# Chunked DeltaNet scan: the chunk inverse by a Horner series of block products, token-major keys by way of DRAM, and another order of the work in a round

## What was changed

The inverse of the 64x64 matrix is now computed from the inverted 16x16 blocks D by one product of the blocks off the diagonal (off) and three terms, T <- D - X T, each a product of full 64x64 matrices with a subtraction on VectorE behind it. This takes the place of x4, t4, u4, x5 and u5. The keys are turned as whole 128x128 tiles during the projections, copied out by ScalarE, written to DRAM (`kt_d`), and loaded token-major for each round; kt in the round goes. The order in a round becomes: r, qs, decays of the chunk 6 ahead, term 2, off of the next chunk, vn, term 0 of the next chunk, av and kv, grams, v's tokens and term 1 of the next chunk. VectorE adds to the state ahead of making the decayed matrices; the base inversion has its pieces at other places; and the loop has one turn fewer.

```diff
-        BASE_AT = {(-1, 2): [(1, 0), (1, 1)], (0, 0): [(1, 2)], (0, 1): [(1, 3), (1, 4)]}
+        BASE_AT = {(-1, 2): [(1, 0), (1, 1)], (0, 0): [(1, 2), (1, 3), (1, 4)]}
         for b in range(2, NCK // 2):
-            BASE_AT |= {(2 * b - 4, 2): [(b, 0)], (2 * b - 3, 0): [(b, 1)], (2 * b - 3, 1): [(b, 2)], (2 * b - 3, 2): [(b, 3), (b, 4)]}
-        CORNER = [(0, 32)] * 4 + [(32, 0)] * 4
+            for key, pieces in (((2 * b - 4, 1), [(b, 0)]), ((2 * b - 3, 0), [(b, 1)]), ((2 * b - 3, 1), [(b, 2)]), ((2 * b - 2, 0), [(b, 3), (b, 4)])):
+                BASE_AT[key] = BASE_AT.get(key, []) + pieces
...
+            def keys_out(i):
+                sp.wait_ge(S["keys_taken"], 3 * (i + 1))
+                for c in range(2):
+                    for h in range(2):
+                        dst = bass.AP(kt_d.tensor, (2 * c + h) * C * 4 * HD + i * HD, [[4 * HD, C], [4 * C * 4 * HD, NT], [1, HD]])
+                        sp.dma_start(dst, keys_turned[i % 2][c * C:(c + 1) * C].rearrange("p (n f) -> p n f", n=NT)[:, :, h * HD:(h + 1) * HD]).then_inc(S[f"keys_out{i % 2}"], 16)
+
+            def keys_in(s):
+                if s - 2 >= 0:
+                    sp.wait_ge(S["kdec_ready"], PAIRS * (s - 1))
+                for d in range(2):
+                    for half in range(2):
+                        sp.dma_start(keys_sb[s % 2][half * C:(half + 1) * C, 4 * d:4 * d + 4, :].rearrange("p a c -> p (a c)"),
+                                     kt_d[CHUNKS[s][d], half ^ d]).then_inc(S[f"keys_in{s % 2}"], 16)
+
+            for i in range(3):
...
+                keys_in(2 * b)
+                keys_in(2 * b + 1)
...
+            def keys_turn(i, r, bank):
+                pe.wait_ge(S["tile_done"], K0 + i + (1 if i < 3 else 2))
+                if r == 2 and i == 3:
+                    pe.wait_ge(S["keys_taken"], 3 * i + 1)
+                elif r != 1 or i < 3:
+                    if 3 * i + r > 0:
+                        pe.wait_ge(S["keys_taken"], 3 * i + r)
+                first, last = ROUNDS[r]
+                for n in range(first, last):
+                    done = turn128(ps[:, bank, (n - first) * P:(n - first + 1) * P], dT[:, 4 + i, n * P:(n + 1) * P], ident)
+                done.then_inc(S["keys_mm"], 1)
...
+                    if K0 <= n - 2 < K0 + 4:
+                        keys_turn(n - 2 - K0, 0, 7)
                     if first <= n - 1 < end:
                         ssq(n - 1)
+                    if K0 <= n - 2 < K0 + 4:
+                        keys_turn(n - 2 - K0, 1, 7 if n - 2 < K0 + 3 else 6)
+                    if n - 2 == K0 + 3:
+                        keys_turn(3, 2, 7)
...
-            for s in range(-1, NCK + 1):
-                now, new, old = 0 <= s < NCK, 0 <= s + AHEAD < NCK, 0 <= s - 1 < NCK
+            x_ = lambda a: xm[:, a, :]
+
+            def t_of(s):
+                return lambda a: tu[s % 3][:, a, a // 4, :]
+
+            def u_of(s):
+                return lambda a: tu[s % 3][:, a, 1 - a // 4, :]
+
+            def off_blocks(s):
+                pe.wait_ge(S[f"tu_in{s % 3}"], landed(s, 3, 2))
+                pe.wait_ge(S["la_ready"], s + 1)
+                product(3, lambda a: la[s % RING][:, 1, a, :], t_of(s)).then_inc(S["off_mm"], 1)
+
+            def term(s, i):
+                if i == 0:
+                    pe.wait_ge(S["off_ready"], s + 1)
+                else:
+                    pe.wait_ge(S["term_ready"], 3 * s + i)
+                product(3 if i == 0 else 2, x_, u_of(s) if i == 0 else t_of(s)).then_inc(S["term_mm"], 1)
+
+            def tokens_in(s):
+                if s == 0:
+                    pe.wait_ge(S["z_ready"], len(TILES) - NA)
+                split((4, 5), 256, feature(s, 2), lambda a: neg_eye, across, stop=False, alone=False)
+
+            for s in range(-1, NCK):
+                now, ahead, new = s >= 0, s + 1 < NCK, s + AHEAD < NCK
                 n = s + AHEAD
-                lt = lambda a: la[s % RING][:, 1, a, :]
-                t_, u_ = (lambda a: tu[s % 3][:, a, a // 4, :]), (lambda a: tu[s % 3][:, a, 1 - a // 4, :])
-                x_ = lambda a: xm[:, a, :]
                 if now:
-                    pe.wait_ge(S[f"tu_in{s % 3}"], landed(s, 3, 2))
-                    pe.wait_ge(S["la_ready"], s + 1)
-                    if s > 0:
-                        pe.wait_ge(S["x5_ready"], s)
-                    product(2, lt, t_).then_inc(S["x4_mm"], 1)
-                if new:
-                    pe.wait_ge(S["gm_ready"], 2 * (n + 1))
-                    if n > 0:
-                        pe.wait_ge(S["la_ready"], n)
-                    decays(n, 0)
-                if old:
-                    pe.wait_ge(S["vn_ready"], s)
-                    pe.wait_ge(S["kdec_ready"], PAIRS * s)
-                    pe.wait_ge(S["r_ready"], s)
-                    split((6, 7), 0, lambda a: rv[:, a, :], lambda a: la[(s - 1) % RING][:, 0, a, :], across, start=False, alone=False).then_inc(S["av_mm"], 1)
-                    split((6, 7), 256, lambda a: kdec[:, a, :], lambda a: rv[:, a, :], across).then_inc(S["kv_mm"], 1)
-                if now:
-                    pe.wait_ge(S["x4_ready"], s + 1)
-                    if s > 0:
-                        pe.wait_ge(S["u5_ready"], 2 * s)
-                    product(3, u_, x_).then_inc(S["t4_mm"], 1)
-                    if s > 0:
-                        pe.wait_ge(S["u4_ready"], s)
-                    product(2, x_, u_).then_inc(S["u4_mm"], 1)
-                    split((4, 5), 0, feature(s, 1), lambda a: eye_st, across).then_inc(S["kt_mm"], 1)
                     if s > 0:
                         pe.wait_ge(S["s_ready"], s)
-                    else:
-                        pe.wait_ge(S["z_ready"], len(TILES) - NA)
-                    split((4, 5), 256, feature(s, 2), lambda a: neg_eye, across, stop=False, alone=False)
-                    pe.wait_ge(S["t4_ready"], s + 1)
-                    for a, (rows, lines) in enumerate(CORNER):
-                        for h in (0, C):
-                            last = mm(ps[h + lines:h + lines + 32, 3, a * C + rows:a * C + rows + 32], lt(a)[h + rows:h + rows + 32, lines:lines + 32],
-                                      t_(a)[h + rows:h + rows + 32, rows:rows + 32], start=True, stop=True)
-                    last.then_inc(S["x5_mm"], 1)
                     pe.wait_ge(S["kd_ready"], 2 * (s + 1))
                     split((4, 5), 256, lambda a: kd[:, a, :], lambda a: state(s)[:, a, :], across, start=False, alone=False).then_inc(S["r_mm"], 1)
-                if new:
-                    grams(n, 0)
-                if now:
-                    pe.wait_ge(S["x5_ready"], s + 1)
-                    pe.wait_ge(S["u4_ready"], s + 1)
-                    for a, (rows, lines) in enumerate(CORNER):
-                        for h in (0, C):
-                            last = mm(ps[h + rows:h + rows + 32, 2, a * C + lines:a * C + lines + 32], x_(a)[h + lines:h + lines + 32, rows:rows + 32],
-                                      u_(a)[h + lines:h + lines + 32, lines:lines + 32], start=True, stop=True)
-                    last.then_inc(S["u5_mm"], 1)
                     pe.wait_ge(S["qd_ready"], 2 * (s + 1))
                     if s > 0:
                         pe.wait_ge(S["o_used"], 2 * s)
                     split((6, 7), 0, lambda a: state(s)[:, a, :], lambda a: qd[:, a, :], along, stop=False, alone=False).then_inc(S["qs_mm"], 1)
-                    pe.wait_ge(S["u5_ready"], 2 * (s + 1))
+                if new:
+                    pe.wait_ge(S["gm_ready"], 2 * (n + 1))
+                    pe.wait_ge(S["la_ready"], n)
+                    decays(n, 0)
+                if now:
+                    term(s, 2)
+                if ahead:
+                    off_blocks(s + 1)
+                if now:
                     pe.wait_ge(S["r_ready"], s + 1)
+                    pe.wait_ge(S["term_ready"], 3 * s + 3)
+                    product(2, t_of(s), lambda a: rv[:, a, :]).then_inc(S["vn_mm"], 1)
+                if ahead:
+                    term(s + 1, 0)
+                if now:
+                    pe.wait_ge(S["vn_ready"], s + 1)
                     pe.wait_ge(S["kdec_ready"], PAIRS * (s + 1))
-                    product(3, u_, lambda a: rv[:, a, :]).then_inc(S["vn_mm"], 1)
+                    split((6, 7), 0, lambda a: rv[:, a, :], lambda a: la[s % RING][:, 0, a, :], across, start=False, alone=False).then_inc(S["av_mm"], 1)
+                    split((6, 7), 256, lambda a: kdec[:, a, :], lambda a: rv[:, a, :], across).then_inc(S["kv_mm"], 1)
+                if new:
+                    grams(n, 0)
+                if ahead:
+                    tokens_in(s + 1)
+                    term(s + 1, 1)
...
+            def keys_taken(i, r, bank):
+                if i - 2 >= 0 and r == 0:
+                    act.wait_ge(S[f"keys_out{i % 2}"], 16 * 4)
+                act.wait_ge(S["keys_mm"], 3 * i + r + 1)
```

(199 more changed lines are left out.)

11 lines of the change are left out of this document (5 added, 6 removed).

## What the kernel has to compute

```python
CHUNK, DN_HEADS, DN_DK, DN_DV, DN_DIRS = 64, 8, 64, 64, 2
def gated_delta_chunked(q, k, v, beta, g, s0):
    B, H, L, DK = q.shape
    DV = v.shape[-1]
    n = L // CHUNK
    q = q.reshape(B, H, n, CHUNK, DK)
    k = k.reshape(B, H, n, CHUNK, DK)
    v = v.reshape(B, H, n, CHUNK, DV)
    beta = beta.reshape(B, H, n, CHUNK)
    g = jnp.cumsum(g.reshape(B, H, n, CHUNK), axis=-1)
    incl = jnp.tril(jnp.ones((CHUNK, CHUNK), dtype=bool))
    strict = jnp.tril(jnp.ones((CHUNK, CHUNK), dtype=bool), -1)
    diff = g[..., :, None] - g[..., None, :]
    decay = jnp.where(incl, jnp.exp(jnp.where(incl, diff, 0.0)), 0.0)
    k_beta = k * beta[..., None]
    v_beta = v * beta[..., None]
    lmat = jnp.where(strict, jnp.einsum('bhnik,bhnjk->bhnij', k_beta, k) * decay, 0.0)
    eye = jnp.eye(CHUNK, dtype=q.dtype)
    tmat = lax.linalg.triangular_solve(eye + lmat, jnp.broadcast_to(eye, lmat.shape),
                                       left_side=True, lower=True, unit_diagonal=True)
    u = jnp.einsum('bhnij,bhnjv->bhniv', tmat, v_beta)
    w = jnp.einsum('bhnij,bhnjk->bhnik', tmat, k_beta * jnp.exp(g)[..., None])
    intra = jnp.where(incl, jnp.einsum('bhnik,bhnjk->bhnij', q, k) * decay, 0.0)
    g_last = g[..., -1]
    q_dec = q * jnp.exp(g)[..., None]
    k_dec = k * jnp.exp(g_last[..., None] - g)[..., None]

    def step(S, xs):
        q_c, k_c, u_c, w_c, a_c, gl_c = xs
        v_new = u_c - jnp.einsum('bhck,bhkv->bhcv', w_c, S)
        o_c = jnp.einsum('bhck,bhkv->bhcv', q_c, S) + jnp.einsum('bhij,bhjv->bhiv', a_c, v_new)
        S = S * jnp.exp(gl_c)[..., None, None] + jnp.einsum('bhck,bhcv->bhkv', k_c, v_new)
        return S, o_c

    xs = tuple(jnp.moveaxis(t, 2, 0) for t in (q_dec, k_dec, u, w, intra, g_last))
    s_final, o = lax.scan(step, s0, xs)
    o = jnp.moveaxis(o, 0, 2).reshape(B, H, L, DV)
    return o, s_final
```

## Baseline

| quantity | value |
|---|---|
| time, median of 3 runs | 2222.26 us |
| span of the profiled execution | 2220.4 us |
| TensorE matmul busy | 2014.9 us (91%) |
| TensorE weight load busy | 1283.5 us (58%) |
| VectorE busy | 1065.7 us (48%) |
| ScalarE busy | 640.2 us (29%) |
| GpSimd busy | 381.1 us (17%) |
| TensorE share of the chain that ended last | 54% |

### Profiler output for the unedited kernel

How to read it: one execution, slowest core, us unless ns; L and a number is a source line. 1 busy time by engine, 2 the same in 40 slices (tenths; PEclk the granted TensorE clock), 3 DMA queues, 4 the chain that set the end, 5 groups by cost and what they waited for, 6 DMA issues and landing times.

```text
span 2220.4 us, 40051 instructions
## 1 busy us (share of the span) xinstructions
PE 2014.9 (91%) x16717; PEld 1283.5 (58%) x16717; DVE 1065.7 (48%) x1871; ACT 640.2 (29%) x1329; POOL 381.1 (17%) x431
## 2 busy tenths in 40 slices
PE   4998999999999868887799999999899699999992
PEld 3556567666555447777655666666455554444441
DVE  2256666563687556666365223222465523333334
ACT  5222666663344323432321010011012111111112
POOL 2000100000000134553202211211120012222210
PEclk9999999999999979999999999999999699999997
DMA  9523300001010034443303223223433767698646
GB/s 335 172 76 117 84 4 2 1 1 50 27 33 0 13 53 84 80 70 59 112 1 104 57 57 85 57 57 92 147 114 119 241 197 198 184 284 227 188 78 217
DMA packets 261329, 226.44 MB, mean 102 GB/s; under 512 B 106588, under 2 KB 223648, under 8 KB 260256
## 3 DMA queue, kind: packets, MB, share of 16 engines
q1 hardware_dynamic: 249856, 184.98, 29.0%
q0 software_dynamic: 11296, 38.91, 7.8%
HBM read 175.15 MB, written 48.55 MB: 101 GB/s over the span
## 4 chain that ended last, share of the span: by engine, by line
PE 54%; DVE 5%; issue 3%; DMA 2%; ACT 1%; PEld 0%; SPq 0%; POOL 0%; DVEq 0%; ACTq 0%; POOLq 0%; PEldq 0%
PE ps L1184 17%; PE ps L1336 11%; PE ps L1346 5%; PE ps L1231 4%; PE ps L1075 3%; PE ps L1172 3%; PE ps L1081 3%; PE ps L1331 1%; PE ps L1225 1%; PE ps L1286 1%; PE ps L893 1%; DVE R L2377 1%; PE ps L883 1%; PE ps L1162 0%; PE ps L885 0%
## 5 line engine op out<-in xcount | busy, mean ns | idle before, releaser
L1184 PE MATMUL ps<-R 128*128 128x320 f32 x1280 | 351.5, 434 | 4.7 <-DVEq L2053 2.3
L1184 PEld LDWEIGHTS ps<-R 128*128 128x128 f32 x1280 | 241.8, 190 | 112.3 <-DVE R L2092 8.0
L907 PE MATMUL ps<-R 128*128 128x512 f32 (+1 forms) x816 | 301.5, 529 | 4.2 <-DVE R L1720 2.0
L1336 PE MATMUL ps<-R 128*128 x560 | 248.0, 596 | 0.9 <-ACT R L1649 0.9
L907 PEld LDWEIGHTS ps<-R 128*128 128x128 f32 x816 | 157.5, 194 | 143.2 <-issue 133.0
L1336 PEld LDWEIGHTS ps<-R 128*128 128x128 f32 x560 | 106.9, 191 | 135.5 <-issue 135.4
L1786 DVE TENSOR_SCALAR_CACHE_REDUCE R<-ps 128x512 f32<-128x512 f32 (+1 forms) x208 | 128.4, 666 | 57.1 <-PE ps L1003 57.0
L1346 PE MATMUL ps<-R 128*128 x280 | 126.2, 593 | 1.6 <-DVE R L2357 1.6
L1022 PEld LDWEIGHTS ps<-cst,R 128*128 128x128 f32 x800 | 86.4, 142 | 57.7 <-issue 45.6
L2357 DVE COPY R<-ps 128x256 f32<-128x256 f32 x35 | 14.9, 424 | 216.1 <-PE ps L1363 216.1
L1500 ACT ACTIVATE R<-R 128x1536 f32<-128x1536 f32 (+1 forms) x80 | 108.6, 1358 | 12.5 <-DVE R L1795 12.4
(11 more groups left out here) (348 smaller groups left out, 2899.8 us busy)
## 6 DMA issues: line engine op xcount, KB each, us to landing
R<-in_w_mod_dram SPq DMA_DIRECT2D x12, 2048.0 KB, 9.2
R<-in_w_in_dram SPq DMA_DIRECT2D x46, 512.0 KB, 5.4
R<-in_w_gate_e_dram SPq DMA_DIRECT2D x16, 1024.0 KB, 6.6
R<-in_w_up_e_dram SPq DMA_DIRECT2D x16, 1024.0 KB, 10.6
R<-in_w_down_e_dram SPq DMA_DIRECT2D x16, 1024.0 KB, 7.4
R<-tu_scratch SPq DMA_DIRECT2D x40, 256.0 KB, 4.5
R<-in_x_sample_dram SPq DMA_DIRECT2D x16, 512.0 KB, 7.1
token_sums<-R SPq DMA_DIRECT2D x10, 512.0 KB, 5.7
```

The source lines that it names most:

```text
L907: last = mm(ps[:, u % 4, 0:w], w_sb[n % NW][:, k, :], hT[:, k, c0:c0 + w], start=(k == 0), stop=(k == KD - 1))
L1184: last = mm(ps[:, bank, 0:HALF], lhs[:, k, :], rhs[:, k, :], start=(k == 0), stop=(k == 3))
L1336: last = mm(ps[:, 2 + t % 2, :], hsT[t % 2][:, k, :], R[:, bass.ds(at + (RB + k * 512), 512)], start=(k == 0), stop=(k == KD - 1))
```

## Timing with the edit

The edit saved 1.3% of the run time.

The kernel after takes 2190.85 us (median of 4 runs, 2184.23 to 2193.39), beside 2221.05 us of the kernel before on the same chip: a ratio of 0.9869, with a 95% interval of 0.9852 to 0.9886, or 29 us less. In the table r is the product k S - v that opens each step of the recurrence, and all times are of one profiled execution each.

What follows compares the result with a forecast made beforehand. TensorE was taken to set the pace in the scan, busy 43.3 and 42.9 us of 50. The terms summed as 2222.3 - 17.6 - 8.5 + 10.5 = about 2206.7 us; the forecast was 2206 us, range 2190 to 2221.

Steps and rivals of the forecast that it cites:

- The net busy time: TensorE in the scan's 20 rounds: corner products and turn of the keys removed, one full product added, net 17.6 us less.
- The unnamed idle time: TensorE's idle pieces in the scan that no engine explains: 6.6 ns a record, 1280 records fewer give back 8.5 us.
- the steps of the round: In the scan, the recurrence should fit in the round, since products for the next chunk stand between its steps.
- The strongest way to a slower kernel: TensorE waits for VectorE in the inverse 1.5 us more each round: 30 us, about 2237 us; chance of slower 0.10.
- The turns of the keys: In the projections, 40 turns of 128x128, taken as 80 records, add 10.5 us, as TensorE has no slack there.
- 1 us for the loads of the keys ahead of the scan: Loads of the keys and their issues ahead of the barrier may cost 1 us; the scan's start may return it.

## Looking back

### Why the prediction was right, and which of its terms were mis-sized

The forecast was 2206 us (2190 to 2221), 16 us less, and the measured time was 2190.85 us, 29 us less by the ratio of 0.9869. Direction and range held, the latter by less than 1 us. The main cause, as forecast, is a lighter stream of TensorE in the rounds of the scan: these fell from 278.7 to 253.1 us, with 19.0 us less of busy time and 22.7 us less of idle time that no engine explains, in which TensorE waits for its next block of instructions. The gap between the 16 us forecast and the 31.1 us by which the profiled execution became shorter lies outside the rounds: the stretch ahead of them was forecast 10.5 us longer and became 4.0 us shorter, and the unchanged stretch behind them came out 1.6 us shorter. With TensorE's work of after put into the order of before the rounds fell by 19.0 us; with the work of before put into the order of after they rose by 13.2 us, and the kernel was slower than before (ratio 1.0068, 1.0046 to 1.0091). The whole time fits less well: with the new work in the old order it was only 8 us below before (ratio 0.9962), as the unchanged stretch behind the scan took 1122.9 us for 1117.0, for a cause that stays open.

- **The net busy time, forecast as 17.6 us less** (two groups of 32x32 corner products and the turn of the keys go, one full product comes): measured 19.0 us less. It held. A part of it may be the clock: the mean granted clock of the rounds rose from 0.95 to 0.97, and 0.05 of 278.7 us less 0.03 of 253.1 us is at most some 6 us, an estimate.
- **The unnamed idle time, forecast to fall by 8.5 us in proportion to the records**: it fell by 22.7 us, from 42.8 to 20.1, and of the terms of the rounds this one was mis-sized by most. The stalls stand at multiples of 126 to 128 matmul records, some 256 instructions with the weight loads; the instruction queue moved 16.4 KB a packet, one for some 250 instructions; and each stall ended 1.2 to 1.7 us after a packet had landed. In six traces two stalls one block apart ended at least 3.3 us apart, or 26 ns a record. So the cost goes not with the number of records but with how fast they run: the corner products and turns ran at some 17 ns a record, the full products at 31. Adding 640 quick records (the turn of the keys, unused) to the kernel after cost 16.3 us in the rounds, 11.6 us of them unnamed idle time; adding 640 of the longer kind (a full product made twice) cost 11.2 us, 0.8 us of them unnamed, although their busy time was 15.7 us for 7.1 us. The change takes away quick records and adds longer ones. The Trainium skill, in "Runtime: NRT & Kernel Launch", section "Instruction fetch mechanics", says that instructions come in blocks of 16 KiB, 256 of them; the packets and the stalls here agree. It also says there that the fetch is mostly hidden behind the rate at which instructions are issued; here it was not, with 42 stalls of 1.0 us on average before the change.
- **That the steps of the round would fit, with no new waits**: they did not quite. TensorE's other idle time in the rounds rose from 9.4 to 25.6 us, most of it for VectorE's subtractions behind the terms and its masking of the off-diagonal blocks, and 6.9 us at once in the first round, where three of the five pieces of a block inversion stand on VectorE ahead of the third term's subtraction. The strongest way to a slower kernel, 1.5 us of waiting for VectorE more in each round, came about at some 0.8 us a round, the waits for all other engines and for DMA taken together. This error and that on the unnamed idle time nearly cancel: the rounds were forecast 26.1 us shorter (17.6 + 8.5) and became 25.5 us shorter. That this sum came out so close is luck.
- **The turns of the keys, forecast as 10.5 us in the projections**: mis-sized by a factor of two and a half. A turn of 128x128 is one record here and not two, 40 in all, although its data are float32 as those of the 64x64 products are, which show as two. A tile of the projections took 20.93 us from one sum of squares to the next where it had taken 19.88, so 1.05 us for 10 turns and 4.2 us for all; and part of that fell into waits that were there already: from the start of the tile ahead of the first turns (652.84 us before, 651.88 us after) to the end of the last product ahead of the scan it took only 1.8 us more.
- **1 us for the loads of the keys ahead of the scan, given back at its start**: both were larger. TensorE's wait for SyncE, which issues the loads, rose from 2.05 to 7.19 us where the engines meet ahead of the scan, and with the first eight loads issued behind that meeting it was 2.04 us again and the first r 5.0 us earlier. From that meeting to the first r it took 27.4 us before and 17.4 us after, since the first inverse is now built while the last tile is finished: with the old work in the new order it took 18.2 us, with the new work in the old order 25.9 us. Net, the first r came 4.0 us earlier.
- **What the order is worth**: with the new work it gives 6.6 us more in the rounds (259.7 to 253.1) and 8 to 9 of the 10 us ahead of the first r; with the old work it costs 13.2 us in the rounds. The 6.6 us rest on one trace of each kernel. Putting back the two moves that the change names, grams ahead of the output and state products and the matrices ahead of the state's add, gave 0.9880 (0.9858 to 0.9902), no difference that the times can tell, and rounds of 248.9 us, shorter by 4.2 us and not longer. Which of the other moves carries the 6.6 us was not tried apart.

### What to carry to other kernels

Where TensorE runs many small products and the profile shows idle pieces with no releaser, count the records between the pieces: if it is always a multiple of the same number, and the pieces end at a fixed time behind a packet of the instruction queue, the engine has run out of instructions, and a quick small product costs as much as a longer one, or more. There, fewer instructions are worth more than their busy time says, and small ones first. When the work of a round is cut, look next at the waits that were hidden: here 16 us of some 42 us came back as waits for other engines, and without the change of order 29 of some 48 us, and an order that suits the light round can be worse for the heavy one.

### What the runs showed of the hardware

The stalls at a fixed count of instructions, each ended 1.2 to 1.7 us behind a packet of 16.4 KB, above. In the kernel before such a packet took about 1.1 us from its start to its landing.

Also, TensorE's granted clock after a pause: in the kernel after, behind the wait of 6.87 us, it is 0.50 of full speed, the lower of its two levels (1.2 of 2.4 GHz), and 62 matmul records take 3.58 us where 63 take 2.05 us elsewhere. The wait in the timeline, then the windows of the wait and of what follows.

```profile
833.70 3.58 PE L1110 MATMUL ps<-R 64*64 64x64 f32 x62 [6.87 <-DVE R L2044]
```

```profile
826.00:833.70 7.70, 0.83 (x30) 0.72 (x25) 7.32 (x13) 1.09 (x4) 3.72 (x5) 0.90 0.07 8
833.70:838.80 5.10, 5.10 (x130) 5.10 (x134) 2.05 (x4) 0.60 (x1) 0.00 (x0) 0.50 0.44 51
838.80:846.00 7.20, 6.30 (x186) 5.63 (x180) 6.07 (x17) 3.30 (x12) 2.87 (x5) 0.99 0.94 182
```

A shortage of instructions can do the same: in the kernel before, behind a stall of 2.36 us, the window from 1003.50 to 1007.00 us has a granted clock of 0.53. So a stall can be paid twice, but its length alone does not tell when: behind a stall of 2.14 us that ended at 970.45 us the clock was 1.00, and behind one of 1.07 us that ended at 1033.91 us it was 0.50. Over the rounds the mean granted clock was 0.95 before, 0.97 after, 0.93 with the new work in the old order and 0.92 with the old work in the new order.
